# A 31-tap depthwise convolution on TensorE: eight phases of 16 channels in place of four of 32, moved through DRAM

### Which function is being tuned?

```python
d = ga * jax.nn.sigmoid(gb)                          # (B, 2048, 1024)
d = causal_depthwise_conv(d, dconv_w) + dconv_b      # 31 taps, 1024 channels
d = jax.nn.silu(layer_norm(d, cnorm_g, cnorm_b))     # over the 1024 channels
y = jnp.concatenate([c_out, d], axis=-1) * jax.nn.silu(g)
return y @ w_out
```

### What does the change do?

The conv works on eight phases of 16 channels in place of four of 32: partition 8 ch + j of a tile is channel ch of 16 in phase j, and u goes from 0 to 255 (`US`). A group of 32 channels becomes two halves e (`E` = 2) of 16 channels, each with five shifts (`NDU` = 5) of 256 columns, in one half of the bank each. The conv of a group is then 2 x 5 matmuls of 128 x 128 by 256 columns in place of 9 by 512. Bias, eviction and SiLU go by halves, as each half has other channels on the same partition; squares and POOL's adds stay whole. The layer norm's column sums add the two halves in PSUM, so mean and 1/std are 256 wide and are broadcast over e.

The channel and the phase change places on partitions, so that a row (channel, phase) is a row of a DRAM tensor `dz` of 1024 rows by 256. SP stores a chunk's `dt` with one DMA, waits for it to land, and loads the four tiles `Z` with one DMA each. The way back is alike: four stores to `yz`, a wait, one load of `yp`. VectorE's product of the next chunk waits for the store in place of the copies into `Z`.

Vectors of the layer that need more columns now (`fm1`) are loaded later than those of layer 0 (`fm`), in the third turn of the loop over the 16 row blocks of layer 0's output. `wt` is 2560 columns wide in place of 1152. Some tiles move to other addresses.

```diff
+PH = 8
+CG = 128 // PH
+US = S // PH
+E = 512 // US
+NDU = (30 + PH - 1) // PH + 1
+WC = NDU * PH
...
+    dz_d = nc.dram_tensor("dz", [8, 128 * PH, US], F32, kind="Internal").ap()
+    yz_d = nc.dram_tensor("yz", [8, 128 * PH, US], F32, kind="Internal").ap()
...
-        dt_ = place("dt", [128, 4, 512], F32, 28736)
-        Zt = [[place("Z", [128, 520], F32, 2080 * (4 * j + g)) for g in range(4)] for j in range(2)]
-        wt = place("wt", [128, 1152], F32, 36928)
-        Wd = [place("Wd", [128, 1152], F32, o) for o in (16640, 21248, 65600)]
...
+        dt_ = place("dt", [128, PH, US], F32, 26880)
+        Zt = [[place("Z", [128, E, US + NDU - 1], F32, 2080 * (4 * j + g)) for g in range(4)] for j in range(2)]
+        wt = place("wt", [128, 32 * E * WC], F32, 35072)
+        Wd = [place("Wd", [128, E, NDU * 128], F32, o) for o in (16640, 21760, 65792)]
...
-                T.wait_ge(w_done, gg + 1)
-                T.wait_ge(z_in[c % 2][g], 64 * (c // 2 + 1))
+                T.wait_ge(w_done, E * (gg + 1))
+                T.wait_ge(z_in[c % 2][g], 16 * (c // 2 + 1))
                 b, f, d = FL["cv", gg]
                 T.wait_ge(drained[b], d - 1)
-                for du in range(9):
-                    ins = T.matmul(banks[b], lhsT=w[:, du * 128:(du + 1) * 128].bitcast(F32R),
-                                   rhs=z[:, du:du + 512].bitcast(F32R), start=(du == 0), stop=(du == 8))
+                for e in range(E):
+                    for du in range(NDU):
+                        ins = T.matmul(banks[b][:, e * US:(e + 1) * US],
+                                       lhsT=w[:, e, du * 128:(du + 1) * 128].bitcast(F32R),
+                                       rhs=z[:, e, du:du + US].bitcast(F32R), start=(du == 0), stop=(du == NDU - 1))
                 ins.then_inc(full[b], 1)
...
-                        T.matmul(banks[b], lhsT=bones[:], rhs=acs[:], start=True, stop=True).then_inc(full[b], 1)
+                        for e in range(E):
+                            ins = T.matmul(banks[b][:, 0:US], lhsT=bones[:], rhs=acs[:, e * US:(e + 1) * US],
+                                           start=(e == 0), stop=(e == E - 1))
+                        ins.then_inc(full[b], 1)
...
-                evict(("cv", gg), Rc[:, gg, :], AF.Identity, bias=fm[:, 32 + gg:33 + gg])
+                A.wait_ge(full[b], f)
+                for e in range(E):
+                    ins = A.activation(out=Rc[:, gg, e * US:(e + 1) * US], in_=banks[b][:, e * US:(e + 1) * US],
+                                       func=AF.Identity, bias=cfm(0, E * gg + e))
+                ins.then_inc(drained[b], 1)
...
-                    A.activation(out=r, in_=r, func=AF.Silu, scale=fm[:, 64 + gg:65 + gg],
-                                 bias=fm[:, 96 + gg:97 + gg]).then_inc(lnb_done, 1)
+                    for e in range(E):
+                        r = Rc[:, gg, e * US:(e + 1) * US]
+                        ins = A.activation(out=r, in_=r, func=AF.Silu, scale=cfm(1, E * gg + e), bias=cfm(2, E * gg + e))
+                    ins.then_inc(lnb_done, 1)
...
                 if c:
-                    for g in range(4):
-                        V.wait_ge(z_in[(c - 1) % 2][g], 64 * ((c - 1) // 2 + 1))
+                    V.wait_ge(dz_out, 16 * c)
...
-                V.tensor_tensor(out=dt_[:, :, tg * 128:(tg + 1) * 128].bitcast(F32R),
-                                in0=banks[b].rearrange("p (u j) -> p j u", j=4),
-                                in1=sig[tg % 2][:].rearrange("p (u j) -> p j u", j=4), op=MUL).then_inc(drained[b], 1)
+                V.tensor_tensor(out=dt_[:, :, tg * US // 4:(tg + 1) * US // 4].bitcast(F32R),
+                                in0=banks[b].rearrange("p (u j) -> p j u", j=PH),
+                                in1=sig[tg % 2][:].rearrange("p (u j) -> p j u", j=PH), op=MUL).then_inc(drained[b], 1)
...
-                V.tensor_tensor(out=Wd[gg % 3][:].rearrange("p (a c) -> p a c", c=32).bitcast(F32R),
-                                in0=id32[:].unsqueeze(1).broadcast_to([128, 36, 32]),
-                                in1=wt[:, gg * 36:gg * 36 + 36].unsqueeze(2).broadcast_to([128, 36, 32]),
-                                op=MUL).then_inc(w_done, 1)
+                for e in range(E):
+                    g0 = (E * gg + e) * WC
+                    V.tensor_tensor(out=Wd[gg % 3][:, e, :].rearrange("p (d c r) -> p d c r", c=CG, r=PH).bitcast(F32R),
+                                    in0=chm[:].unsqueeze(1).unsqueeze(3).broadcast_to([128, NDU, CG, PH]),
+                                    in1=wt[:, g0:g0 + WC].rearrange("p (d r) -> p d r", r=PH).unsqueeze(2)
+                                    .broadcast_to([128, NDU, CG, PH]), op=MUL).then_inc(w_done, 1)
...
+                Q.dma_start(out=dz_d[c].rearrange("(p j) u -> p j u", j=PH), in_=dt_[:]).then_inc(dz_out, 16)
+                Q.wait_ge(dz_out, 16 * (c + 1))
                 for g in range(4):
                     if c >= 2:
                         b, f, d = FL["cv", 4 * (c - 2) + g]
                         Q.wait_ge(full[b], f)
-                    for j in range(4):
-                        Q.dma_start(out=Zt[c % 2][g][32 * j:32 * j + 32, 0:512],
-                                    in_=dt_[32 * g:32 * g + 32, j, :]).then_inc(z_in[c % 2][g], 16)
+                    Q.dma_start(out=Zt[c % 2][g][:, :, 0:US],
+                                in_=dz_d[c, 32 * PH * g:32 * PH * (g + 1), :].rearrange("(e p) u -> p e u", p=128)
+                                ).then_inc(z_in[c % 2][g], 16)
             for c in range(8):
+                for g in range(4):
+                    Q.wait_ge(lnb_done, 4 * c + g + 1)
+                    Q.dma_start(out=yz_d[c, 32 * PH * g:32 * PH * (g + 1), :].rearrange("(e p) u -> p e u", p=128),
+                                in_=Rc[:, 4 * c + g, :].rearrange("p (e u) -> p e u", e=E)).then_inc(yz_out, 16)
                 if c >= 2:
                     Q.wait_ge(lnc_done, c - 1)
-                for g in range(4):
-                    Q.wait_ge(lnb_done, 4 * c + g + 1)
-                    for r in range(4):
-                        Q.dma_start(out=yp[c % 2][32 * g:32 * g + 32, r, :],
-                                    in_=Rc[32 * r:32 * r + 32, 4 * c + g, :]).then_inc(yp_in[c % 2][g], 16)
+                Q.wait_ge(yz_out, 64 * (c + 1))
+                Q.dma_start(out=yp[c % 2][:], in_=yz_d[c].rearrange("(p r) u -> p r u", r=PH)).then_inc(yp_in[c % 2], 16)
```

More of the change, by code:

```diff
@@ L328, in build @@
         xn1 = [place("xn", [128, 2048], BF16, 16384 + 4096 * j) for j in range(2)]
-        tmp0 = [place("tmp", [128, 512], F32, 73792 + 2048 * j) for j in range(2)]
-        w1ct = [place("w1c", [128, 16, 256], BF16, o) for o in (45120, 57408)]
-        sig = [place("sig", [128, 512], F32, 53312 + 2048 * j) for j in range(2)]
-        dt_ = place("dt", [128, 4, 512], F32, 28736)
-        Zt = [[place("Z", [128, 520], F32, 2080 * (4 * j + g)) for g in range(4)] for j in range(2)]
-        wt = place("wt", [128, 1152], F32, 36928)
-        Wd = [place("Wd", [128, 1152], F32, o) for o in (16640, 21248, 65600)]
[L337 to L344, removed]
+        tmp0 = [place("tmp", [128, 512], F32, 73984 + 2048 * j) for j in range(2)]
+        w1ct = [place("w1c", [128, 16, 256], BF16, o) for o in (45312, 57600)]
+        sig = [place("sig", [128, 512], F32, 53504 + 2048 * j) for j in range(2)]
+        dt_ = place("dt", [128, PH, US], F32, 26880)
+        Zt = [[place("Z", [128, E, US + NDU - 1], F32, 2080 * (4 * j + g)) for g in range(4)] for j in range(2)]
+        wt = place("wt", [128, 32 * E * WC], F32, 35072)
+        Wd = [place("Wd", [128, E, NDU * 128], F32, o) for o in (16640, 21760, 65792)]
+        sqs = [place("sq", [128, 512], F32, 70912 + 2048 * j) for j in range(2)]
+        acs = place("acs", [128, 512], F32, 75008)
+        acq = place("acq", [128, 512], F32, 77056)
+        wg1 = [place("wg1", [128, 16, 128], BF16, o) for o in (45312, 49408, 53504)]
+        gs = [place("gs", [128, 2048], F32, o) for o in (26880, 57600, 65792)]
+        yp = [place("yp", [128, PH, US], F32, o) for o in (16640, 35072)]
+        mean = place("mean", [128, US], F32, 24832)
+        rstd = place("rstd", [128, US], F32, 24832 + 4 * US)
         w1st = [place("w1s", [128, 16, 512], BF16, o) for o in (0, 16416)]
@@ L376, in build @@
         wg1_ch = sems("wgate1_in", 3)
-        yp_in = [sems("yp%d_in" % j, 4) for j in range(2)]
+        yp_in = sems("yp_in", 2)
         w1s_in = sems("w1s_in", 2)
@@ L664, in tensor_program @@
                         T.wait_ge(drained[b], d - 1)
-                        T.matmul(banks[b], lhsT=bones[:], rhs=acq[:], start=True, stop=True).then_inc(full[b], 1)
+                        for e in range(E):
+                            ins = T.matmul(banks[b][:, 0:US], lhsT=bones[:], rhs=acq[:, e * US:(e + 1) * US],
+                                           start=(e == 0), stop=(e == E - 1))
```

(27 more changed lines are left out.)

76 lines of the change are left out of this document (39 added, 37 removed).

### What does the profiler show before the change?

How to read it: one execution, slowest core, us unless ns; L and a number is a source line. 1 busy time by engine, 2 the same in 40 slices (tenths; PEclk the granted TensorE clock), 3 DMA queues, 4 the chain that set the end, 5 groups by cost and what they waited for, 6 DMA issues and landing times.

```text
span 2171.4 us, 35256 instructions; the slowest of 8 cores (2164.6 to 2171.4 us)
## 1 busy us (share of the span) xinstructions
PE 2114.1 (97%) x12232; PEld 1098.1 (51%) x12460; DVE 971.4 (45%) x1158; ACT 624.1 (29%) x1234; POOL 609.4 (28%) x651
## 2 busy tenths in 40 slices
PE   5999999999999999999999999999999999999998
PEld 3544566666666444444445555544444444444443
DVE  5500177777777687444433232266422222222222
ACT  4511255555554311233322222333000000012221
POOL 0000166666666401233323333400000000003333
PEclk9999999999999999999999999999999999999999
DMA  9442066667676528766661313263422222463444
GB/s 269 124 68 30 16 87 91 94 96 93 87 97 97 86 46 126 175 194 194 194 147 39 78 39 78 54 132 83 81 39 39 39 40 39 78 117 139 152 151 160
DMA packets 203982, 216.61 MB, mean 100 GB/s; under 512 B 162337, under 2 KB 173089, under 8 KB 190241
## 3 DMA queue, kind: packets, MB, share of 16 engines
q1 hardware_dynamic: 180674, 142.52, 27.2%
q0 software_dynamic: 23136, 71.83, 21.2%
HBM read 198.04 MB, written 33.55 MB: 107 GB/s over the span
## 4 chain that ended last, share of the span: by engine, by line
PE 92%; DMA 4%; issue 1%; POOL 1%; DVE 1%; ACT 1%; SPq 0%; POOLq 0%; DVEq 0%; ACTq 0%
PE ps L430 58%; PE ps L694 10%; PE ps L621 9%; PE ps L509 5%; PE ps L640 3%; PE ps L554 2%; PE ps L523 2%; DMA ATt<-At 2%; PE ps L532 1%; PE ps L581 1%; DMA wg<-w0g 1%; PE ps L442 1%; DMA xq<-x 1%; DMA R<-xn 0%; SPq L1452 0%
## 5 line engine op out<-in xcount | busy, mean ns | idle before, releaser
L430 PE MATMUL ps<-R,w1s 128*128 128x512 bf16 x2008 | 440.1, 379 | 2.1
L1271 POOL TENSOR_TENSOR At<-Cr 128x512 bf16<-128x512 f32 (+3 forms) x320 | 289.3, 914 | 272.4 <-DVE Cr L972 234.5
L430 PE MATMUL ps<-R,wg 128*128 128x512 bf16 x1500 | 333.4, 379 | 2.0 <-issue 0.2
L430 PEld LDWEIGHTS ps<-R,w1s 128*128 128x128 bf16 x2048 | 200.4, 98 | 241.6
L430 PE MATMUL ps<-R,wh 128*128 128x512 bf16 x1005 | 250.4, 379 | 1.2
L430 PEld LDWEIGHTS ps<-R,wg 128*128 128x128 bf16 x1536 | 149.5, 98 | 176.3 <-issue 2.1
L430 PE MATMUL ps<-R,w1c 128*128 128x512 bf16 x1000 | 221.8, 379 | 3.3 <-DMA R<-xn 1.9
L972 DVE TENSOR_TENSOR_SCAN Cr<-ps,Cr,msk 128x512 f32<-128x512 f32 (+2 forms) x192 | 207.9, 1083 | 31.5 <-ACT ps L769 10.3
L769 ACT ACTIVATE ps<-ps 128x512 f32<-128x512 f32 (+3 forms) x320 | 164.9, 520 | 152.8 <-PE ps L523 120.7
L972 DVE TENSOR_TENSOR_SCAN Cr<-ps,msk 128x512 f32<-128x512 f32 (+3 forms) x128 | 143.1, 1119 | 107.6 <-ACT ps L769 88.4
L621 PE MATMUL ps<-R,R 128*128 128x512 bf16 x753 | 167.7, 379 | 0.8
(11 more groups left out here) (132 smaller groups left out, 1985.7 us busy)
## 6 DMA issues: line engine op xcount, KB each, us to landing
xr<-x SPq DMA_DIRECT2D x16, 1024.0 KB, 8.0
x1s<-xr SPq DMA_DIRECT2D x16, 1024.0 KB, 5.1
w1s<-w1s POOLq DMA_DIRECT2D x8, 2048.0 KB, 14.8
xr<-x1s SPq DMA_DIRECT2D x16, 1024.0 KB, 7.2
out<-xr SPq DMA_DIRECT2D x15, 1024.0 KB, 4.8
wh<-w0h POOLq DMA_DIRECT2D x32, 384.0 KB, 6.1
xt<-x SPq DMA_DIRECT2D x8, 1024.0 KB, 15.3
xq<-x SPq DMA_DIRECT2D x8, 1024.0 KB, 17.6
```

Of the source, the lines that this page charges most:

```text
L430: ins = T.matmul(banks[b], lhsT=w[:, dc, c0:c0 + 128], rhs=src[:, dc, tg * 512:(tg + 1) * 512], start=(dc == 0), stop=(dc == 15))
L1271: G.tensor_tensor(out=At[t % 5][:, 0:n], in0=C[:, 512 * c:512 * c + n], in1=C[:, 512 * c + 1:512 * c + 1 + n], op=SUB).then_inc(sub_done, 1)
```

### How long did it take before?

| | |
|---|---|
| device time, median of the runs | 2173.82 us |
| device time, lowest | 2172.74 us |
| profiled execution, span of the slowest core (core 4) | 2171.4 us |
| spans of the eight cores in it | 2164.6 to 2171.4 us |
| mean granted clock of TensorE, by core | 0.998 to 0.999 |
| instructions on the slowest core | 35256 |
| DMA packets, bytes | 203982, 216.61 MB |

### What happened to the run time?

Faster: a run takes 0.87% less time than it did.

The changed kernel takes 2154.57 us in the median, the kernel before 2173.86 us on the same chip: a ratio of 0.9913, 95% interval [0.9899, 0.9926]. That is 19.3 us less where 21.9 were forecast.

A forecast was written before the change was run, and what follows sets the result against it. TensorE, busy 97% of the span, was taken as the bound. Conv matmuls -23.8, last four groups -0.6 and chunk 0 +2.5 gave -21.9 us: 2173.8 to 2151.9 us, range 2143 to 2174.

The forecast's parts named there:

- The conv matmuls: 28 of 32 conv groups on TensorE: ten matmuls of 256 columns at 0.124 us, 0.85 us less a group, gain 23.8 us.
- The bf16 rows: TensorE's bf16 matmuls, 0.056 us apart at 128 columns and 0.216 at 512: columns alone set the spacing.
- the far bound of 0.55: Conv matmuls of 256 columns as slow as the norm's plain f32 ones, 0.55 us each: 2283 us, chance 0.03.
- The bound of 0.11: Conv matmul spacing cannot fall under 0.11 us, as two f32 weight loads began that far apart; gain then 27.7 us.
- The last four groups: Conv groups ahead of the column sums: TensorE waits some 3 us for POOL's adds, so gain only 0.6 us.
- Chunk 0: First conv's Z through DRAM, beside POOL's w1c load: loss between none and 5.8 us, taken as 2.5.
- Chunks 1 to 7: Z's store and loads through DRAM end 9.7 us after the fill, wanted at 16.3: cover 6.6 us, no cost.
- Edits at nothing: Weight building 0.3 us more a group, product perhaps doubled, norm chain 10.4 us: all off TensorE's path, cost nothing.
- the first: Conv groups: the f32 weight load bounds instead of the matmul, 0.189 us spacing, 2170.7 us; chance 0.14.
- second: Conv groups: weight load and columns run one after the other, 0.297 us a matmul, 2204.5 us; chance 0.08.
- the fourth: Conv groups: the change frees no columns and a group stays at 2.09 us; no chance of its own given.
- the third: DRAM round trip of Z late at every chunk, 11 us x 7 = 77 us: 2229 us; chance 0.08.

The follow-up runs named there:

- halved matmuls: Against the changed kernel, each conv matmul of 256 columns becomes two of 128 with the same weights; one execution, 2183.49 us.
- store-first kernel: Against the changed kernel, POOL's w1c load for chunk 2 waits until chunk 0's Z has landed; ratio 0.9913 to the kernel before.
- four-phase kernel: Changed kernel with four phases of 32 channels again, keeping the new way through DRAM; median 2177.34 us, ratio 1.0015 to the kernel before.
- the other move: POOL's w1c load waits for chunk 0's Z; added to the changed kernel with the column sums two fills later, rerun ratio 0.9871 to the kernel before, median 2147.76 us.

### Why the prediction held, and where it missed

The time, the sign and the mechanism came out: 2154.57 us against 2151.9, inside the range. By its steps, on core 3 against the rows of before:

- **The conv matmuls.** 0.119 us a matmul, not 0.124: 28 x 0.90 = 25.2 us, forecast 23.8. The bf16 rows were the right neighbours and the far bound of 0.55 far off. The bound of 0.11, read from one pair of loads, has its like in the halved matmuls, at 0.109, whatever sets it there; at 256 columns it just does not bite. The Trainium skill, "TensorE: Matmul & The Clock Gate", section "The mechanism", has the rule, cited ahead of the result, that a load overlaps a running matmul only on other row groups; a sentence ahead of it also lets a load into a background weight buffer go ahead. Here loads recorded at 0.189 us stand 0.119 us apart, over all rows, so the measurement decides against the rule of row groups for this case.
- **The last four groups: this step failed.** The idle time was 2.9 us, as worked out (some 3), and up to the sums the stage gained 0.8 us (11.61 from the first group to the sums, 12.38 before). But the step priced idle time at its length alone. Behind it the clock fell: the sums to the next projection took 3.75 us, 2.32 before, and 249 projections took 54.95 us where 0.216 each are 53.8. On core 4, which waited 3.0 us and kept its clock, the sums to the next projection took 2.32 us as before, so the 1.4 us more are the clock's. Forecast a gain of 0.6, measured a loss of 0.7 there and 1.2 behind it.
- **Chunk 0.** Forecast a loss of 2.5 us, measured a wait of 2.4; that the middle of two bounds came so near is luck, as the wait was 0.9 to 2.7 us over the cores. Its reason, POOL's load just ahead of the store, is what the store-first kernel shows. Missed again: the clock behind it, 8.61 - 6.92 = 1.7 us. The first group, 1.44 us, is 0.25 over the others too, but that is not the clock. On core 5, which waited 1.4 us and kept the clock at 1.00, the chain has:

```profile
1140.66 1.43 PE ps L654 x10
1142.10 6.92 PE ps L443 x32
```

- **Chunks 1 to 7.** At chunk 2 the loads go out from 1197.0 and land within some 4 us; the conv there begins at 1207.07. Cover some 6 us, forecast 6.6.
- **Edits at nothing.** None is on TensorE's path. VectorE's wait for the copies went from 93.4 us to 7.7, once, and gave nothing, as forecast. The weights take 68.3 / 32 = 2.13 us a group, 0.6 more and not 0.3; the product did not double (1.12 against 1.08); two half evictions take 26.7 / 32 = 0.83 us, forecast 0.92; the norm's chain 11.5 us, forecast 10.4, inside the bank cover.

The sum: -25.2 - 0.8 + 1.4 + 1.2 + 2.4 + 1.7 + 0.25 = -19.05 us, against spans of 2152.5 and 2171.4, -18.9. That it closes so nearly is partly luck: the two spans are of different cores, and the cores of one execution lie up to 9 us apart. The bigger gain of the columns, 1.4 us over the forecast, hid part of the 4.3 us (1.4 + 1.2 + 1.7) that the two clock falls cost, and so the forecast came nearer than its steps. The prediction also took 2% as about what a measurement of this kernel can tell; the interval here is 0.27% wide.

Of the rivals, the first and second (loads as the bound) and the fourth are out by the 1.19 us groups; the third, a late round trip at every chunk, by the waits and by the four-phase kernel.

What stays open: why w1c's load holds SP's store back as it does (11.65 us to land, 4.6 at chunk 2), what sets the floor of 0.109 us, and why a wait of 0.8 to 2.8 us at chunk 0 brings the clock down on two or three cores of eight (six with the halved matmuls) and not on others; no run here tells. That single executions of one kernel differ by several us goes with the falls, at these places and at others (between 735 and 770 us on one to four cores of every trace, the one before too), but was not taken apart.

### What carries over to other kernels?

When TensorE is the bound, price each idle time that a change opens in front of it with the lower clock that can follow: 2.9 us of idle cost up to some 3 more. Look then for work to put there; moving a consumer two fills later took the wait and the clock fall away, which the time shows only together with the other move. And halving the columns of a matmul pays only down to a floor in the spacing, here 0.109 us: sixteen phases would be 4 x 3 matmuls of 128 columns, by 0.109 us each an estimated 1.31 us a group, more than the 1.19 of eight phases.

### What was not expected of the hardware?

- The granted clock went from 2.4 to 1.2 GHz for 3.4 or 6.8 us around the end of a wait of 2.9 us on 26 of 32 cores of four traces (the three of the changed kernel and the store-first kernel), on all eight with 5.4 us, and on none of the cores where TensorE had matmuls to run instead or waited 0.6 us.
- Matmuls whose f32 weight loads the profile lists at 0.189 us stood 0.119 us apart at 256 columns and 0.109 at 128: the listed length of the load is not a floor.
- A 1 MB store on SP's queue landed 11.65 us after its issue when a weight load of POOL went out 1 us ahead of it, 3.9 us at the same place in the store-first kernel, and 4.6 us at chunk 2, where that load came 7 us later.
